# The sums of the weights' blocks in a fast matrix product's units, issued on GpSimd where VectorE issued them

**Profile.** One profiled execution on the slowest core, in us unless ns is written; L12 is line 12 of the kernel. 1 busy time (PEld: TensorE's weight loads), 2 busy tenths in 40 slices (PEclk: granted clock), 3 DMA queues, 4 the chain that ended last, 5 costly groups with the idle time before them and its releaser, 6 DMA issues. The chain is left out here.

```text
span 1683.4 us, 30017 instructions
## 1 busy us (share of the span) xinstructions
PE 1647.3 (98%) x12559; PEld 1565.4 (93%) x12559; DVE 935.4 (56%) x1407; ACT 600.8 (36%) x1029; POOL 187.8 (11%) x226
## 2 busy tenths in 40 slices
PE   7999999999999999999999999999999999999998
PEld 6999988888889989999997899999999999999997
DVE  6422244445441135555554489777777766758755
ACT  5311144434443326333223435333333334524212
POOL 4100000000000004420003332000000000000001
PEclk9999999999999999999999999999999999999999
DMA  9665342232217757525352212222222335416224
GB/s 355 231 215 192 126 144 88 94 118 92 82 53 225 229 152 227 146 69 167 128 198 101 76 50 77 96 96 96 96 96 96 104 111 185 156 58 225 76 79 195
DMA packets 179294, 227.29 MB, mean 135 GB/s; under 512 B 15521, under 2 KB 148913, under 8 KB 176984
## 3 DMA queue, kind: packets, MB, share of 16 engines
q1 hardware_dynamic: 158728, 207.94, 37.3%
q10 hardware_dynamic: 19424, 17.21, 3.2%
q0 software_dynamic: 1008, 0.23, 0.1%
HBM read 165.09 MB, written 60.25 MB: 134 GB/s over the span
## 5 line engine op out<-in xcount | busy, mean ns | idle before, releaser
L1336 PE MATMUL ps<-acts_hi,w_hi 128*128 128x352 f32 x384 | 132.8, 346 | 2.9 <-ACT out_z L1168 2.3
L1459 PE MATMUL ps<-acts_hi,w_hi 128*128 128x352 f32 x384 | 128.7, 335 | 3.9 <-PEq L1077 2.3
L3912 PE MATMUL ps<-t_hi,w_hi 128*128 128x264 f32 x640 | 129.7, 284 | 0.9 <-DVE w_lo L3085 0.9
L3912 PE MATMUL ps<-t_hi,w_lo 128*128 128x264 f32 x640 | 130.3, 285 | 0.0
L3912 PE MATMUL ps<-t_lo,w_hi 128*128 128x264 f32 x640 | 129.8, 284 | 0.0
L1459 PE MATMUL ps<-acts_hi,w_lo 128*128 128x352 f32 x384 | 124.2, 324 | 0.0
L1459 PE MATMUL ps<-acts_lo,w_hi 128*128 128x352 f32 x384 | 123.9, 323 | 0.0
L1336 PE MATMUL ps<-acts_hi,w_lo 128*128 128x352 f32 x384 | 123.4, 321 | 0.0
L1336 PE MATMUL ps<-acts_lo,w_hi 128*128 128x352 f32 x384 | 123.3, 321 | 0.0
L3081 ACT ACTIVATE w_hi<-w_raw 128x512 fp32r<-128x512 f32 x108 | 67.0, 630 | 157.1 <-PE ps L3912 94.3
L3912 PEld LDWEIGHTS ps<-t_hi,w_hi 128*128 128x128 f32 x640 | 99.6, 189 | 1.1 <-issue 1.1
(11 more groups left out here) (512 smaller groups left out, 4068.9 us busy)
## 6 DMA issues: line engine op xcount, KB each, us to landing
w_raw<-in_w_up SPq DMA_DIRECT2D x22, 1024.0 KB, 5.9
w_raw<-in_w_in SPq DMA_DIRECT2D x21, 1024.0 KB, 5.6
w_ada_chunks<-in_w_ada ACTq DMA_DIRECT2D x32, 512.0 KB, 7.2
c_raw<-piece_scratch SPq DMA_DIRECT2D x14, 1056.0 KB, 5.5
w_raw<-in_w_down SPq DMA_DIRECT2D x11, 1024.0 KB, 5.1
z_scratch<-out_z SPq DMA_DIRECT2D x48, 176.0 KB, 1.8
z_scratch<-gate_ev SPq DMA_DIRECT2D x48, 176.0 KB, 4.3
piece_scratch<-conv SPq DMA_DIRECT2D x32, 264.0 KB, 3.3
```

The lines of the kernel that those rows point to most:

```text
L1336: mm = pe.matmul(ps[:, BZ, 0:TB], w[wi][:, k, j * P:(j + 1) * P], (acts_hi, acts_lo)[ai][:, k, b * TB:(b + 1) * TB], start=(m == 0), stop= ...
L1459: mm = pe.matmul(ps[:, bank, 0:TB], w[wi][:, k, j * P:(j + 1) * P], (acts_hi, acts_lo)[ai][:, k, b * TB:(b + 1) * TB], start=(n == 0), sto ...
L3912: mm = pe.matmul(ps[:, bank + q, 0:QW], w[wi][:, k, :], columns(ai, k, q), start=(first and n == 0), stop=(n == len(order) - 1), skip_grou ...
```

**Old kernel.**

| what | value |
|---|---|
| median of 3 runs | 1684.47 us (1684.12 to 1688.21) |
| the profiled execution's own time | 1685.11 us |
| its span | 1683.4 us |
| mean granted TensorE clock | 0.997 |
| PE busy | 1647.3 us, 98% of the span |
| DVE busy | 935.4 us, 56% |
| ACT busy | 600.8 us, 36% |
| POOL busy | 187.8 us, 11% |
| down projection's units and pairs | from 1423 us to 1638.6 us of the span |

**Task.**

```
u = jnp.einsum('btd,df->btf', h, w_up)
a, b = u[..., :D_FF], u[..., D_FF:]
...
out = jnp.einsum('btf,fd->btd', jax.nn.gelu(conv, approximate=True) * b, w_down)
```

**Patch.** The four sums of each of the 8 units, 32 instructions in all, are issued on GpSimd. The two functions move there word for word (with `pool` for `dve`), and GpSimd runs them for all units in a row after its last copies of the up projection. Their calls go from VectorE's order; nothing else in that order moves. Every wait is kept.

```diff
+                    def down_sums(u):
+
+                        n = chunk_of(u)
+                        pool.wait_ge(w_loaded[n % 2], loads_of(FFN0 + n))
+                        if u == first_of(1):
+                            pool.wait_ge(u_prod, product(u - 1, A22))
+                        elif u > first_of(1):
+                            pool.wait_ge(u_prod, product(u - 1, PS1))
+                        elif u > first_of(0):
+                            pool.wait_ge(wp_lo, product(u - 1, PS1))
+                        a21 = weight_part(u, PS1)
+                        pool.tensor_tensor(weight_sum(u, PS1), a21, weight_part(u, A22), ALU.add).then_inc(s_sum, 1)
+                        pool.wait_ge(s_sum, sum_count(u, PS1))
+                        pool.tensor_tensor(a21, weight_part(u, A11), a21, ALU.subtract).then_inc(s_sum, 1)
+
+                    def down_sums_in_place(u):
+
+                        pool.wait_ge(wp_lo, product(u, A12))
+                        pool.wait_ge(s_sum, sum_count(u, PS3))
+                        a11, a12 = weight_part(u, A11), weight_part(u, A12)
+                        pool.tensor_tensor(a11, weight_sum(u, PS1), a11, ALU.subtract).then_inc(s_sum, 1)
+                        pool.wait_ge(s_sum, sum_count(u, PS2))
+                        pool.tensor_tensor(a12, a12, a11, ALU.subtract).then_inc(s_sum, 1)
+
+                    for u in range(UNITS_UP, UNITS):
+                        down_sums(u)
+                        down_sums_in_place(u)
...
                     piece_lo(dve, u, A11)
                     piece_lo(dve, u, A12)
-                    down_sums(u)
-                    down_sums_in_place(u)
                     c_low(0, A11)
                     c_low(0, PS2)
...
-                        if not closes:
-                            down_sums(u + 1)
-                        elif g == 0:
+                        if closes and g == 0:
                             g_low(1)
-                        else:
+                        elif closes:
...
                         down_add(u, PS1)
                         if not closes:
-                            down_sums_in_place(u + 1)
                             piece_lo(dve, u + 1, PS2)
...
                             pair_add(1)
-                            down_sums(u + 1)
                             pair_add(2)
-                            down_sums_in_place(u + 1)
                             pair_add(3)
```

More of the change, by code:

```diff
@@ L3616, in pair_lo @@
                         split_lo(dve, PAIR_CHUNK[i] % 2, FFN0 + 3 + i)
[L3618 to L3640, removed]
                     def g_sums_first(i):
```

**Predicted.** TensorE, busy nearly throughout at full clock, was taken as the bound. Terms -0.66 + 0.46 + 1.24 + 1.20 + 1.20 = +3.44 us took the median from 1684.47 to 1687.9 us; range for all 1684.2 to 1690.8.

**Effect.** The kernel needs nearly the same time, 0.21% more.

The changed kernel takes 1690.33 us in the median of 14 runs, the kernel before 1686.76 us in the 14 runs beside it. The ratio is 1.0021, with a 95% interval of 1.0014 to 1.0029: 0.21% slower, beyond the measurement's doubt and within the 0.3% that I had called "no change to tell". The forecast was +3.44 us on 1684.47 us, which is 1.0020.

A forecast was written before the change was run, and what follows sets the result against it.

The forecast's parts named there:

- unit 22 gets its late addition back: Unit 22: without two sums ahead of it, VectorE's addition of PS1 no longer delays TensorE, -0.66 us.
- from there to the last `pair_add`: Between the groups: a GpSimd sum of unit 26 delays `c_low` and `pair_add(0)` behind it, +0.46 us.
- unit 26, to A22's addition: Unit 26: additions of PS1 and PS3 end late, 1.90 us, less 0.66 us lost there before: +1.24 us.
- unit 27: Unit 27: PS3's addition, behind lo PS2 that waits for GpSimd's sums, ends 3.75 us after release: +1.20 us.
- unit 28, and on to the last addition: Unit 28: the same chain as in unit 27, once more +1.20 us.
- rule of 2.55 us: Down projection: an addition ending more than 2.55 us after its own release delays TensorE by the excess.
- length of a sum: One sum on GpSimd takes 1.30 us, with ends of 1.05 and 1.45 us; striding shows no price.
- turn-taking: GpSimd's sums and VectorE instructions with two SBUF inputs, such as lo pieces and `c_low`, each wait for the other's whole instruction.
- the rival without it: The engines overlap and only slower sums count: units 27 and 28 lose 0.7 us each; +0.7 us total, chance 0.15.
- Sums of 1.05 us: Rival: the chain stays under cover, middle units lose at most 0.2 us; 0.3 to 1.3 us faster, chance 0.10.
- of 1.44 us and more: Rival: GpSimd's sums are slower here, so the same chain costs over 5.1 us; chance 0.20.
- the freed VectorE count for more: Rival: small losses of TensorE before VectorE's additions return, 2 us or so faster; chance 0.03.

The follow-up runs named there:

- experiment 4: The changed kernel, but for units 27 to 29 GpSimd begins PS4's sum only when VectorE has made lo PS2: median 1688.38 us, ratio 1.0013 to the kernel before.
- experiments 7 and 8: VectorE's order rewritten throughout, TensorE's additions ahead of pieces that can wait; sums on GpSimd (7) or VectorE (8): 0.9990 and 0.9986 of the kernel before.
- experiment 5: The changed kernel with PS1's sum made twice on GpSimd in units 27 to 29: median 1697.52 us, ratio 1.0066 to the kernel before.

**Why the prediction was right.**

Each term, measured between the same additions in the two profiles:

| term | forecast | measured |
|---|---|---|
| unit 22 gets its late addition back | -0.66 | 17.46 - 18.12 = -0.66 |
| from there to the last `pair_add` | +0.46 | 86.07 - 85.77 = +0.30 |
| unit 26, to A22's addition | +1.24 | 22.45 - 21.11 = +1.34 |
| unit 27 | +1.20 | 21.71 - 20.44 = +1.27 |
| unit 28, and on to the last addition | +1.20 | 42.32 - 40.88 = +1.44 |
| sum | +3.44 | +3.69 |

The ends of these pieces are A22's addition of unit 22 (1470.42 and 1471.41), the last `pair_add` (1556.19 and 1557.48), A22's addition of units 26 and 27 (1577.30, 1597.74 and 1579.93, 1601.64), and the last addition.

**The rule of 2.55 us held.** Unit 27's addition of PS3 ended 3.82 us after its release: 1.27 us by the rule, 1.27 us measured. In unit 26 the rule gives 0.41 us for PS1 and 1.58 us for PS3, less the 0.66 us of before: 1.33 us, where 1.34 were measured.

**The length of a sum held.** Undisturbed sums take 1.28 to 1.30 us; striding and writing in place show no price. The 1.12 us worked out by proportion was too low. Unit 27 was underrated by 0.07 us: the first sum starts 0.11 us after its release, not 0.07, and the gap before the third is 0.14 us, not 0.08, less 0.03 us for sums slightly shorter than 1.30. From unit 28 on, another 0.17 us is spread over products of 2.95 us in place of 2.92; its cause is open.

**The turn-taking held**, where the rival without it would have given +0.7 us, and where experiment 4 takes back 0.53 to 0.56 us of each unit. The rule of the page SBUF — State Buffer in the Trainium skill ("Who interferes with whom") covers both sides as experiment 4 shows them: two SBUF inputs wait, one doesn't.

**At the pair the size was off by 0.16 us.** `c_low` was 0.50 us longer, a little more than forecast, but I had left out the transfer with which this chain begins (TensorE waits for VectorE's row of long instructions, and VectorE for the transfer): the second pair's activations landed 6.95 us after their issue, and 7.12 us before. The row (from `g_low(1)` to `pair_add(0)`) starts when they are there, 3.13 us after the addition of PS2 in unit 25 in place of 3.30. The row itself takes 14.24 us in place of 13.75. That is +0.49 - 0.17 = +0.32 us, so the small miss is two terms of opposite sign. In the eight profiles whose chain runs through the transfer it took 6.6 to 7.5 us, while the row took 13.74 or 13.75 us with the second group's sums on VectorE and 14.23 to 14.25 us with them on GpSimd: only its start moves. From the two chains that ended last, before and with the change:

```profile
1514.21 7.12 DMA g_raw<-g_scratch
...
1523.36 0.04 DVE g_lo L3613
...
1515.20 6.95 DMA g_raw<-g_scratch
...
1524.18 0.04 DVE g_lo L3640
```

**The rivals.** Sums of 1.05 us, or of 1.44 us and more, did not appear, and experiment 4 rules out that the two engines overlap freely. Nor did the freed VectorE count for more in the change. But there was more for it to win than I saw. I had noted TensorE's wait in units 22 and 26 and at the pair and not the one in unit 25: its addition of PS1 is released at 1522.98 and ends at 1526.34. It is worth 0.81 us by the same rule and is among what experiments 7 and 8 win.

**What to carry to other kernels.**

Work may go to a slower idle engine if the chain through it has slack at its consumer's queue, not only at its consumer. Here the weights were wanted some 11 us later, and yet over 1 us was lost in each of three units, because the instruction that waited for them stood in VectorE's order in front of one that TensorE needed at once. Put what TensorE waits for ahead of whatever can wait; that alone gave more than the second engine did. Before giving GpSimd elementwise work, look at which VectorE instructions read two inputs from SBUF in that stretch: where two meet, one of them waits until the other has ended (lo PS2 took 1.23 us in place of 0.69, a sum 2.81 in place of 1.29).

**What the runs showed of the hardware beyond that.**

A break of TensorE can cost more than its length. In experiment 5 a break of 2.67 us and one of 2.19 us were followed by some 3.3 us at a granted clock of 0.50 (1.2 GHz), which cost 1.5 us more each time. The break of 2.18 us in unit 27 wasn't, nor were those of 0.95 to 1.33 us in the changed kernel: the granted clock stayed at 1.00. So the length of a break hardly decides it alone, and no run here shows what does. A loss worked out from late additions can therefore be too small, as it was here by 3 us.
